# Attention with the keys on partitions, and the maxima taken from rounded scores

### What does this kernel compute?

```python
def mla_attend(qn, qr, kn, kr, v):
    s = jnp.einsum('bqhd,bkhd->bhqk', qn, kn) + jnp.einsum('bqhr,bkr->bhqk', qr, kr)
    p = jax.nn.softmax(s.astype(jnp.float32) * MLA_SCALE, axis=-1).astype(v.dtype)
    return jnp.einsum('bhqk,bkhd->bqhd', p, v)

    # in token_mixer
    o_x = mla_blockwise(qn_x, qr_x, jnp.concatenate([kn_c, kn_x], 1), jnp.concatenate([kr_cc, kr_x], 1),
                        jnp.concatenate([vv_c, vv_x], 1))
    if not with_ctx:
        return y, None
    o_c = mla_attend(qn_c, qr_c, kn_c, kr_cc, vv_c).reshape(bsz, uc.shape[1], MLA_HEADS * V_HEAD)
```

### What does the change do?

The keys go on partitions. A step takes 128 keys of a pair of heads and all 512 queries (`score(g, j)`), and its probabilities are at once in the layout that the product with the values wants (`attend(g)`), so there are no transposes of probabilities. The sum over the keys runs over partitions now: VectorE adds the probability tiles of a pair, and one product with ones (`total`) gives the totals, already spread over 64 rows. They are inverted on VectorE at full width, in halves that are placed in steps of the next pair (`invert`), and GpSimd multiplies the result of all pairs but the last. The maximum of a query must be known before the scores are made. It is taken from rounded scores: ScalarE copies queries and keys of the next pair to fp32r, `unit` makes rough scores of 128 queries with the queries on partitions, VectorE takes their maxima as a column, `turn_rows` turns the columns to a row, and that row becomes row 96 of the queries, against a row of ones in the keys. The units of the next pair are spread over the steps of this one; those of the first pair stand between the projections of keys and values. The modulation products go to other steps, but are the same.

```diff
-    probs = [core.ranks[:, at + i * T:at + (i + 1) * T] for i in range(2)]
-    pt = core.ranks[:, at + 2 * T:at + 4 * T].rearrange("p (k j t) -> p k j t", k=NT, j=2)
+    probs = [core.ranks[:, at + n * TX:at + (n + 1) * TX] for n in range(4)]
+    sums = [core.ranks[:, at + (4 + j) * TX:at + (5 + j) * TX] for j in range(2)]
+    ctx_sums = [core.rope[:, j * TC:(j + 1) * TC] for j in range(2)]
+    round_keys, round_queries = ([tile[:, j, 0:T] for j in range(2)] for tile in (core.ring_high, core.ring_low))
...
-    spread = core.conv[:, SPARE:SPARE + 2 * P].rearrange("p (i t) -> p i t", t=P)
-    small_max, small_sum, small_recip = (core.small[:, n:n + 4] for n in (8, 12, 16))
+    recip = core.conv[:, SPARE:SPARE + TX]
+    recip_ctx = core.rope[:, 2 * TC:3 * TC]
+    small_max = core.conv[:, SPARE + TX + P:SPARE + TX + P + 40]
+    row_gap, last_totals = 32, bank(core, 6, TC)
...
-    scores, turn, result, mod_bank = [gemm(core, 0), gemm(core, 1)], gemm(core, 2, 2 * 512), bank(core, 6, P), bank(core, 7, 512)
+        "projected", "kr_step", "kr_rotated", "one_ready", "kr_copied", "raw_copied", "rope_step", "q_rotated", "even_copied", "odd_copied",
+        "v_copied", "v_copied_by_act", "rounded", "rough_scored", "max_ready", "rows_turned", "rows_copied", "odd_rows_copied", "scored", "exp_ready",
+        "added", "attended", "totaled", "result_copied", "totals_copied", "inverted", "divided")}
+    rough, scores, result, totals = gemm(core, 0), [bank(core, 2 + j, TX) for j in range(2)], bank(core, 4, TX), bank(core, 5, TX)
+    ctx_result, rows, mod_bank = core.ps[:, TX + TC:2 * TX], bank(core, 6, TX), bank(core, 7, 512)
...
+    items = NT + 1 if both else NT
+    steps_of = [(p, i) for p in range(PAIRS) for i in range(items)]
+    units = [(j, r) for j in range(2) for r in range(NTX)] + ([(j, NTX) for j in range(2)] if both else [])
+    units_of = {1: (0, 1), 2: (2, None), 3: (3, 4), 4: (5, None), 5: (6, 7), 6: (8, 9)} if both else {i: (2 * i - 2, 2 * i - 1) for i in range(1, 5)}
+    row_sets, closings = (2, 2) if both else (1, 1)
+    adds_of_pair = 2 * (items - 1)
+    def unit_at(p, i, j):
+        return units_of.get(i, (None, None))[j] if p + 1 < PAIRS else None
...
+        def unit(p, u):
+            j, r = units[u]
+            n = p * len(units) + u
+            if r in (0, NTX):
+                pe.wait_ge(s["rounded"].sem, s["rounded"].at(4 * p + (2 * j + 2 if p else j + 3)))
+            if n:
+                pe.wait_ge(s["max_ready"].sem, s["max_ready"].at(n))
+            if both and p >= 2 and u == 0:
+                pe.wait_ge(s["result_copied"].sem, s["result_copied"].at(2 * (p - 1)))
+            if r < NTX:
+                for a, b in parts(T):
+                    mm = pe.matmul(rough[:, a:b], round_queries[j][0:QH, r * P:(r + 1) * P], round_keys[j][0:QH, a:b],
+                                   start=True, stop=True, skip_group_check=True)
+            else:
+                for c in range(NT - NTX):
+                    mm = pe.matmul(rough[:, c * TC:(c + 1) * TC], round_queries[j][0:QH, TX + c * P:TX + (c + 1) * P],
+                                   round_keys[j][0:QH, TX:T], start=True, stop=True, skip_group_check=True)
+            mm.then_inc(s["rough_scored"].sem, 1)
+        def turn_rows(p, ctx):
+            pe.wait_ge(s["max_ready"].sem, s["max_ready"].at((p + 1) * len(units) if ctx else p * len(units) + 2 * NTX))
+            for r in range(NTX, NT) if ctx else range(NTX):
+                at = (r - NTX if ctx else r) * P
+                mm = pe.matmul(rows[ctx * 64:ctx * 64 + row_gap + 1, at:at + P], small_max[:, r:r + row_gap + 1], core.ident,
+                               start=True, stop=True, skip_group_check=True)
+            mm.then_inc(s["rows_turned"].sem, 1)
...
+        def score(g, j):
+            p, i = steps_of[g]
+            if g:
+                pe.wait_ge(s["exp_ready"].sem, s["exp_ready"].at(2 * g - 1 + j))
+            elif j == 0:
+                pe.wait_ge(s["v_copied"].sem, s["v_copied"].at(1))
+                pe.wait_ge(s["v_copied_by_act"].sem, s["v_copied_by_act"].at(1))
+            copied = s["odd_rows_copied" if j else "rows_copied"]
+            if i == 0:
+                pe.wait_ge(copied.sem, copied.at(row_sets * p + 1))
+                if j == 0:
+                    pe.wait_ge(s["kr_copied"].sem, s["kr_copied"].at(2 * p + 2))
+            if i < NT:
+                mm = pe.matmul(scores[j], keys_of[2 * p + j][0:QH + 1, i * P:(i + 1) * P], queries[j][0:QH + 1, p, 0:TX],
+                               start=True, stop=True)
             else:
+                pe.wait_ge(copied.sem, copied.at(row_sets * p + 2))
+                for x in range(NT - NTX):
+                    mm = pe.matmul(scores[j][:, x * TC:(x + 1) * TC], keys_of[2 * p + j][0:QH + 1, TX + x * P:TX + (x + 1) * P],
+                                   queries[j][0:QH + 1, p, TX:T], start=True, stop=True, skip_group_check=True)
+            mm.then_inc(s["scored"].sem, 1)
+        def total(p, ctx):
+            n = p * closings + ctx
+            pe.wait_ge(s["added"].sem, s["added"].at(adds_until(p, NT if ctx else NT - 1, 1)))
+            last_ctx = ctx and p + 1 == PAIRS
+            if n and not last_ctx:
+                pe.wait_ge(s["totals_copied"].sem, s["totals_copied"].at(n))
+            for j in range(2):
+                source, to = (ctx_sums[j], last_totals if last_ctx else totals[:, 0:TC]) if ctx else (sums[j], totals)
+                mm = pe.matmul(to[j * VH:(j + 1) * VH, :], core.ones[:, 0:VH], source, start=True, stop=True, skip_group_check=True)
+            mm.then_inc(s["totaled"].sem, 1)
+        def attend(g):
+            p, i = steps_of[g]
+            n = p * closings
+            pe.wait_ge(s["exp_ready"].sem, s["exp_ready"].at(2 * g + 2))
+            if g == 0:
                 pe.wait_ge(s["v_copied"].sem, s["v_copied"].at(3))
                 pe.wait_ge(s["v_copied_by_act"].sem, s["v_copied_by_act"].at(3))
-            for i, k in enumerate(key_tiles(n)):
-                mm = pe.transpose(turn[:, k * P:(k + 1) * P], probs[j][:, i * P:(i + 1) * P], core.ident)
...
+            if i < NT:
+                if i == 0 and p:
+                    pe.wait_ge(s["result_copied"].sem, s["result_copied"].at(n - 1 if both else n))
+                for j in range(2):
+                    mm = pe.matmul(result[j * VH:(j + 1) * VH, :], values[:, i, 2 * p + j, :], probs[(2 * g + j) % 4],
+                                   start=(i == 0), stop=(i == NT - 1), skip_group_check=True)
+            else:
+                if p:
+                    pe.wait_ge(s["result_copied"].sem, s["result_copied"].at(n))
+                for x in range(NT - NTX):
+                    for j in range(2):
+                        mm = pe.matmul(ctx_result[j * VH:(j + 1) * VH, :], values[:, NTX + x, 2 * p + j, :],
+                                       probs[(2 * g + j) % 4][:, x * TC:(x + 1) * TC], start=(x == 0), stop=(x == NT - NTX - 1),
+                                       skip_group_check=True)
+            mm.then_inc(s["attended"].sem, 1)
+            if i >= NT - 1:
+                total(p, i == NT)
+        for g, (p, i) in enumerate(steps_of):
+            first, second = unit_at(p, i, 0), unit_at(p, i, 1)
+            score(g, 0)
+            if i == items - 1 and p + 1 < PAIRS:
+                turn_rows(p + 1, 0)
+            if first is not None:
+                if g == 1:
+                    pe.wait_ge(s["v_copied_by_act"].sem, s["v_copied_by_act"].at(3))
+                unit(p + 1, first)
+            score(g, 1)
+            if g:
+                attend(g - 1)
+            if second is not None:
+                unit(p + 1, second)
+            if g in mod_steps:
+                b = mod_steps.index(g)
                 if b:
                     turn_mods(b - 1)
+                else:
+                    pe.wait_ge(s["v_copied"].sem, s["v_copied"].at(3))
                 mod_rows_pair(core, pe, run, *at_group("mod", 2 * b), mod_in)
-            if j:
-                pe.wait_ge(s["copied"].sem, s["copied"].at(wide(n + 1)))
...
+            if i == 0 and both:
+                turn_rows(p, 1)
+        attend(len(steps_of) - 1)
+        for b in range(len(mod_steps), n_steps):
+            turn_mods(b - 1)
+            mod_rows_pair(core, pe, run, *at_group("mod", 2 * b), mod_in)
+        turn_mods(n_steps - 1).then_inc(mod_turned.sem, 1)
...
-        def exponent(n):
-            act.wait_ge(s["max_ready"].sem, s["max_ready"].at(n + 1))
-            x = n % 4
-            act.activation(probs[n % 2][:, 0:width(n)], scores[n % 2][:, 0:width(n)], ACT.Exp, bias=small_max[:, x:x + 1],
-                           accum_out=small_sum[:, x:x + 1]).then_inc(s["exp_ready"].sem, 1)
+        def exponent(g, j):
+            p, i = steps_of[g]
+            act.wait_ge(s["scored"].sem, s["scored"].at(2 * g + j + 1))
+            if g >= 2:
```

(224 more changed lines are left out.)

23 lines of the change are left out of this document (7 added, 16 removed).

### What did one profiled run look like?

How to read it: one execution, slowest core, us unless ns; L and a number is a source line. 1 busy time by engine, 2 the same in 40 slices (tenths; PEclk the granted TensorE clock), 3 DMA queues, 4 the chain that set the end, 5 groups by cost and what they waited for, 6 DMA issues and landing times. The chain is left out here.

```text
span 3384.4 us, 50799 instructions
## 1 busy us (share of the span) xinstructions
PE 3263.0 (96%) x19092; PEld 2666.3 (79%) x19092; DVE 1830.9 (54%) x2865; ACT 1196.4 (35%) x1796; POOL 1080.7 (32%) x538
## 2 busy tenths in 40 slices
PE   5999999999999999999999999999999989999998
PEld 4888667788888888888777677778888867788886
DVE  2869544613258342345997454138333576777634
ACT  2233244632244231223542446234322364323223
POOL 2523100432233322222441004443444414344442
PEclk7999999999999999999999999999999989999999
DMA  6222245022221222222322341332333221233332
GB/s 185 64 58 58 48 139 168 7 66 59 62 63 56 63 63 63 64 64 61 86 75 53 107 119 44 93 94 75 94 94 94 88 77 53 81 93 93 95 97 76
DMA packets 549140, 270.29 MB, mean 80 GB/s; under 512 B 55922, under 2 KB 547146, under 8 KB 548827
## 3 DMA queue, kind: packets, MB, share of 16 engines
q1 hardware_dynamic: 547330, 267.20, 27.8%
q10 hardware_dynamic: 889, 0.30, 0.0%
q0 software_dynamic: 736, 0.17, 0.0%
HBM read 265.50 MB, written 2.10 MB: 79 GB/s over the span
## 5 line engine op out<-in xcount | busy, mean ns | idle before, releaser
L374 POOL TENSOR_TENSOR weights_low<-weight_ring,weights_high 128x1024 fp32r<-128x1024 f32 (+1 forms) x403 | 965.1, 2396 | 1760.9 <-ACT weights_high L365 1760.6
L365 ACT ACTIVATE weights_high<-weight_ring 128x1024 fp32r<-128x1024 f32 (+1 forms) x408 | 410.1, 1006 | 1134.2 <-PE ps L475 1049.2
L470 PE MATMUL ps<-features_high,weights_high 128*128 128x512 f32 (+1 forms) x1888 | 640.1, 354 | 4.6 <-DVE features_low L2276 4.6
L471 PE MATMUL ps<-features_low,weights_high 128*128 128x512 f32 (+1 forms) x1888 | 636.7, 354 | 0.0
L470 PEld LDWEIGHTS ps<-features_high,weights_high 128*128 128x128 f32 x1888 | 356.0, 189 | 63.8 <-DVE features_low L2276 5.4
L471 PEld LDWEIGHTS ps<-features_low,weights_high 128*128 128x128 f32 x1888 | 355.7, 188 | 55.3 <-issue 0.2
L475 PE MATMUL ps<-features_high,weights_low 128*128 128x512 f32 (+1 forms) x1888 | 384.9, 351 | 0.0
L470 PE MATMUL ps<-u_high,weights_high 128*128 128x512 f32 (+2 forms) x944 | 369.2, 394 | 11.5 <-ACT weights_high L365 3.3
L471 PE MATMUL ps<-u_low,weights_high 128*128 128x512 f32 (+2 forms) x944 | 362.5, 388 | 0.0
L475 PEld LDWEIGHTS ps<-features_high,weights_low 128*128 128x128 f32 x1888 | 305.6, 188 | 47.4
L1249 DVE SCALAR_TENSOR_TENSOR conv<-conv,vectors 128x512 f32<-128x512 f32 (+1 forms) x480 | 306.1, 708 | 1.2 <-DVE conv L1157 0.9
(11 more groups left out here) (583 smaller groups left out, 4964.5 us busy)
## 6 DMA issues: line engine op xcount, KB each, us to landing
weight_ring<-in_w_in SPq DMA_DIRECT2D x262, 256.0 KB, 3.2
weight_ring<-in_w SPq DMA_DIRECT2D x256, 256.0 KB, 3.0
weight_ring<-in_w_mod SPq DMA_DIRECT2D x192, 256.0 KB, 3.8
weight_ring<-in_w_up SPq DMA_DIRECT2D x88, 256.0 KB, 3.1
weight_ring<-in_w_out SPq DMA_DIRECT2D x48, 256.0 KB, 3.1
weight_ring<-in_w_down SPq DMA_DIRECT2D x32, 256.0 KB, 3.1
weight_ring<-in_w_mla_out SPq DMA_DIRECT2D x32, 128.0 KB, 2.3
weight_ring<-in_w_conv_out SPq DMA_DIRECT2D x32, 128.0 KB, 2.2
```

The costliest lines, as they stand in the source:

```text
L365: act.activation(core.ring_high[:, split_slot(run, q), 0:n], core.ring[:, slot, 0:n], ACT.Copy).then_inc(core.high_ready.sem, 1)
L374: pool.tensor_tensor(core.ring_low[:, split_slot(run, q), 0:n], core.ring[:, (run.first + q) % SLOTS, 0:n], high.bitcast(F32), ALU.subtrac ...
L470: pe.matmul(to, w_high[:, k, 0:m], high(k, a, b), start=(first and k == ks[0]), stop=False, skip_group_check=True)
L471: pe.matmul(to, w_high[:, k, 0:m], low(k, a, b), start=False, stop=False, skip_group_check=True)
```

### What were the times without the change?

| | |
|---|---|
| median of 3 runs | 3384.39 us (3382.92 to 3387.18) |
| the profiled execution | 3386.64 us, span 3384.4 us |
| PE busy | 3263.0 us, 96% |
| PEld busy | 2666.3 us, 79% |
| DVE busy | 1830.9 us, 54% |
| ACT busy | 1196.4 us, 35% |
| POOL busy | 1080.7 us, 32% |
| mean granted clock | 0.983 |

### What happened to the run time?

New time over old: 0.9974, so close to no change.

The kernel after takes 3374.72 us in the median (3368.41 to 3377.38), beside 3384.39 us before. The ratio is 0.9974, 95% interval 0.9967 to 0.9981, so it is faster, by 6 to 11 us. A gain of 22 us was forecast and 9.7 us came; the range of 3344 to 3380 us holds the time.

The account below looks back on a forecast made before the run. The prediction took TensorE to bound the attention rounds; 3384.4 us less 40 us gross plus 18 us given back made 3362 us, range 3344 to 3380 us.

Parts of the forecast that it names:

- TensorE sets the pace: Attention rounds: TensorE, busy 124.22 of 125 us at full clock, bounds them, so its work per pair counts first.
- 40 us gross: Both attention layers: TensorE's dropped work less added work saves 16 us in the second layer and 24 in the first.
- the dropped work: Attention rounds: transposes and spread of the totals go, 4 x 2.2 = 8.7 us per pair of heads.
- the added work: Per pair: eight rough products 3.0 us, one total product 1.0 and four turned rows 0.9.
- Scores were held to cost the same: Attention scores on TensorE: they keep their volume, so no change was counted.
- Values were held to cost the same too: Attention products with the values on TensorE: they keep their volume, so no change was counted.
- The first layer's 24 us: First layer's attention: estimated gross saving, above the second's 16 us because of context tiles with short, waiting rounds.
- The new waits: Attention steps: VectorE and TensorE nearly level and both in order, so 5 us of new waits per layer.
- The bare ends: Each stage's end: a total, a reciprocal in two halves and a multiplication stand bare, 3 to 6 us.
- the 18 us to be given back: Both layers: new waits, bare stage ends and the first pair's work ahead of the loop cost 18 us together.
- The price of the wide reciprocal: VectorE, per pair: a reciprocal over 512 columns costs about 6 us, from small ones differing 24 ns for two columns.
- The strongest way to the other side: Attention: VectorE delays rough products, whose one buffer stops TensorE every step; 10 us longer, 3394 us; chance of slower 0.07.

### Why was the prediction right in its direction and wrong in its size?

**The main cause.** The kernel became 9.7 us faster (3384.39 to 3374.72 us, ratio 0.9974, 0.9967 to 0.9981), all of it, as far as the two attention stages show, in the first layer, because the new order drops TensorE's transposes of the probabilities but pays for most of them with other TensorE work. In the first layer's attention the transposes and the spread of the totals had held TensorE for 40.7 us; rough products (16.7), turned rows of maxima (6.2) and totals (6.0) took 28.9 back, the end of the stage got 3.5 us longer, values and projections 1.2 us shorter, and the stage went from 175.0 to 165.4 us. In the second layer, which has no context queries, 30.9 us went and 21.7 came (13.9, 4.0 and 3.8), scores and values cost 5.6 us more, the end 5.0 us more, and the stage went from 140.8 to 142.2 us. With the change in the second layer alone the kernel took 3383.61 us beside 3383.58.

**TensorE sets the pace: right.** The prediction read it from TensorE's 124 busy of 125 us. It holds after the change: cutting the rough products of 512 queries from 768 to 256 keys, with VectorE's work held equal, shortened the two stages by 14.1 us and the kernel by 12.4 us (3371.72 to 3359.29). Relieving VectorE instead, with maxima over 256 instead of 768 scores, 0.53 us less for each of 64, shortened the stages by 3.4 us only.

**40 us gross: the step that failed.** The prediction said that the dropped work less the added work is worth 16 us of TensorE's time in the second layer and 24 in the first, 40 us gross. Read from start to start it was 30.9 - 21.7 = 9.2 us in the second layer and 40.7 - 28.9 = 11.8 in the first, 21 us. In the second layer a pair of heads was to get 3.9 us cheaper and got 0.4 us cheaper (28.9 to 28.5 us), waits included. Term by term, in that layer:
- The dropped work was priced by lengths in the timeline (2 x 0.87 + 0.44 = 2.2 us a round, 35 us in the layer). Lengths overlap: the transposes of 1932.66 would end at 1933.53, and the spread behind them starts at 1933.47. From start to start it was 30.9 us: 4 us too much.
- The added work was priced at 4.9 us a pair, 19.6 in the layer, and measured 21.7: 2 us too little. Rough products were forecast at 3.0 us a pair and measured 3.5; rows and totals at 1.9 a pair and measured 2.0.
- Scores were held to cost the same in either order. They rose from 44.4 to 48.1 us. A score of 768 columns had held TensorE for 1.39 us (44.4 / 32), one of 512 columns for 0.96, which is 45.9 us for 48 of them; the rest is waits, most of them at the first steps.
- Values were held to cost the same too and rose from 23.4 to 25.2 us. Without waits their 24 pieces are 23.7 us, 1.01 us for most of them; the rest is two waits: in two pairs the rough product behind the values waits 0.71 us for a maximum that stands behind a 1.75 us reciprocal in VectorE's queue.

The first layer's 24 us were an estimate without rows of its own: 8 us more than the second layer's for its context rounds. These had held TensorE for 9.8 us of transposes and spreads (40.7 less the second layer's 30.9), and the rough products, rows and totals that replace them took 7.2 us (28.9 less 21.7), so the context rounds gave 2.6 us gross and not 8.

**The new waits: right in one layer, absent in the other.** The prediction took 13 us off for new waits and for the first pair's work ahead of the loop, in both layers together. Scores, values and projections, with the waits in them, cost 5.5 us more in the second layer and 1.2 us less in the first, 4.3 us in all.

**The bare ends: in the right place, but counted about once.** A total, the reciprocals and a multiplication were forecast to stand bare at each stage's end, 3 to 6 us, and the ends got 3.5 and 5.0 us longer. But the 18 us to be given back hold only about 5 us for them beside the 13 us above, and 8.5 came. In the second layer the chain is a reciprocal that still belongs to the third pair (1.74 us), GpSimd's multiplication with it (1.27), two reciprocals (1.76 and 1.74) and the last multiplication (0.69), and the modulation copies, for which TensorE waits, queue between them. The prediction had the last pair's part of this chain and not the third pair's. Putting copies in place of all wide reciprocals won 4.0 us of that stage and 1.3 us of the first one. So 21 - 4.3 - 8.5 = 8.2 us came of the stages, where 40 - 18 = 22 were forecast.

**The price of the wide reciprocal: too high.** The prediction worked out 6 us for 512 columns from two tiny ones, 12 ns a column. It measured 1748 ns for 256, 6.8 ns a column, 3.5 us for 512. A copy of the same size took 289 ns. The Trainium skill, page "VectorE: DVE Perf Modes", section "First, the fixed hardware budget", says that the reciprocal is an iterative division with a repeat count of 8; the trace shows 6 times the time of the copy. VectorE was less loaded than the 24 of 25 us for each pair that were forecast: it was busy for 20.1 of 28.5 us in a middle pair of the second layer, and for 66.81 us of the 106 us of that layer's steps. The strongest way to the other side (VectorE stopping TensorE in every step, 3394 us) did not come about.

**What the runs leave open.** In the kernel before, one transpose for each head in place of all and half the spread made the stages only 13.5 and 12.5 us shorter (one run), where the starts promised 29 and 24. Part of the old transposes lay over the wait for the small reciprocal, 6.7 us of the second layer by the trace of that kernel, and half the spread held TensorE nearly as long as the whole (0.36 and 0.37 us). So a share of the 40.7 and 30.9 us was time that the old order could not lose by fewer transposes; the new order has no such wait. How long the dropped work would take without that wait is not known. The change in the first layer alone was not run; its 9.6 us are read from the trace. And 9.7 us of the whole against 8.2 us in the two stages leaves 1.5 us, less than the runs of one kernel differ.

### What carries over to other kernels?

Price TensorE work from start to start of neighbouring instructions, not by the lengths in the timeline, and price each added piece by its columns plus the waits of its buffer. A transposition that is avoided by a second, rougher computation of the same thing is worth only the difference: in the second layer 30.9 us went and 21.7 came, and the new waits and the longer end took the rest. Look at the last pair of a stage by itself; work that is spread over the steps of the next pair has no next pair there.

### What did the runs show of the hardware?

The clock fell at the end of the second layer's stage. The busy times of each engine for the last steps and behind them, with the granted clock:

```profile
1892.00:1998.00 106.00, 103.54 (x752) 46.89 (x754) 66.81 (x93) 39.33 (x65) 2.55 (x2) 1.00 0.51 148
1998.00:2002.60 4.60, 2.23 (x40) 1.13 (x36) 3.15 (x4) 0.00 (x0) 1.27 (x1) 1.00 0.29 65
2002.60:2007.30 4.70, 2.94 (x36) 2.29 (x36) 2.99 (x5) 0.00 (x0) 0.00 (x0) 0.52 0.80 220
2007.30:2011.00 3.70, 3.65 (x18) 3.68 (x19) 2.23 (x5) 2.57 (x3) 2.04 (x3) 0.50 0.24 70
```

Up to the end of the steps the granted clock is 1.00 (2.4 GHz). TensorE was busy for 2.23 of the next 4.60 us, and then the clock is about half (1.2 GHz), into the mLSTM stage. The first transposes there and the key products behind them, up to the state products, took 8.2 us (2007.35 to 2015.60) where they took 5.5 before (2016.84 to 2022.35), at a granted clock of 1.00. That is 2.7 us more, outside the attention. Behind the first layer's stage the clock was low for a while in both kernels (0.70 over 589.40 to 595.00 before, 0.72 over 579.00 to 585.00 after), and the same products took 9.5 us in either, so nothing was lost there. That a pause of TensorE is followed by the slow clock is also what the Trainium skill says, page "TensorE: Matmul & The Clock Gate", section "HAM oscillation — how this bites in real kernels"; this trace agrees, with a loss of 2.7 us. With the change in the second layer alone the same product behind the gap also took 1.94 us.

In these traces a copy of one partition is no cheaper than one of all: VectorE's copy of a 1x512 row from PSUM took 686 ns, and a 128x512 copy from PSUM 691 ns.
